# Projection terms in another order, unpadded attention, a later choice of rows, last loads in pieces

### Which function is being tuned?

```python
h = rmsnorm(x, norm_mix)
p = split_cols(h @ w_in)                      # q, k, v, gates of all mixers, merge gates
o_a, o_b, o_c = nsa_mixer(p, ...), hgrn2_mixer(p, ...), gla_mixer(p, ...)
proj = jnp.einsum('nbtw,nwd->nbtd', branches, w_branch)
x = x + jnp.sum(sigmoid(merge_gate) * proj, axis=0) @ w_out
h = rmsnorm(x, norm_ffn)
# route each row to one of 4 groups, then to 2 of its 8 experts
for each expert e:
    gate, up = jnp.split(h @ w_gate_up[e], 2)
    y += (silu(gate) * up * weight_of_row[:, e]) @ w_down[e]
x = x + y
```

### What does the change do?

- In the projections the loop over the three products is now outside the loop over the output parts, and the parts are taken so that successive matmuls write different banks.
- Keys and values of the attention are no longer padded: each head's product uses half the rows (scores) or half the columns (values) of TensorE's array. Both branches of a head pair go through the softmax as one unit of four; the positions of its steps change.
- In the expert stage the next rows are chosen after the transposes of gate and up, into `pj[1]` instead of `pj[0]`, and turned within the down product. ScalarE takes the sigmoid before it copies the rows.
- The last expert's weights are loaded in smaller pieces, each with a semaphore of its own.
- Around the router one half of the kept rows is written later, and TensorE has more filler transposes.

```diff
@@ -160,17 +160,19 @@
     hgb = at("hgb", [P, 4, T], o + 4 * K)
     st2 = at("st2", [P, 4, P], o + 8 * K)
     o += 11 * K
-    kz = at("kz", [P, 2, KV, T], o)
+    kz = at("kz", [P, 2, T], o)
+    sb1 = at("sb1", [P, 2, 1024], o + 2 * K)
     wbuf = at("wbuf", [P, 4, T], o); o += 4 * K
-    vz = at("vz", [P, TT, 2, KV, P], o)
+    vz = at("vz", [P, TT, 2, P], o)
     zb0 = at("zb0", [P, 4, T], o); o += 4 * K
     ax = at("ax", [P, 2, 32, 16], o)
+    am = at("am", [P, 2, 4, 4], o)
     sq = at("sq", [P, 6, T], o)
     zb1 = at("zb1", [P, 4, T], o); o += 4 * K
     vcb = at("vcb", [P, 4, P], o); o += 2 * K
     ptc = at("ptc", [P, TT, P], o); o += K
     STG = o - 3 * K
-    sb = at("sb", [P, 2, KV, T], o)
+    sb0 = at("sb0", [P, 2, KV * T], o)
     rr = at("rr", [P, 6, T], o)
     st = at("st", [P, 8, P], o + K)
     stg = at("stg", [P, 1024], STG)
...
@@ -334,6 +335,7 @@
     A0 = 26
     CM = A0 + 4
     AT0 = CM + 31
+    SOFT = 3
     HG0 = AT0 + 38
     GL0 = HG0 + 40
     NL = 8
@@ -486,14 +488,14 @@
 
             wu = [wr[:, u % 3, h, k * 512:k * 512 + w] for h in range(2)]
             if pan["kind"] == "n":
-                for tt in range(TT):
-                    for n, (ah, wh) in enumerate(((hi, hi), (lo, hi), (hi, lo))):
+                for n, (ah, wh) in enumerate(((hi, hi), (lo, hi), (hi, lo))):
+                    for tt in range(TT):
                         mm = pe.matmul(bank[:, tt * 512:(tt + 1) * 512], a_(ah, tt), wu[wh],
                                        start=first and n == 0, stop=last and n == 2)
             else:
-                for m in range({"q": 4, "t": 4, "t3": 3}[pan["kind"]]):
-                    rows_ = 48 if pan["kind"] == "t3" and m == 2 else P
-                    for n, (ah, wh) in enumerate(((hi, hi), (lo, hi), (hi, lo))):
+                for n, (ah, wh) in enumerate(((hi, hi), (lo, hi), (hi, lo))):
+                    for m in (0, 2, 1, 3) if pan["kind"] != "t3" else (0, 2, 1):
+                        rows_ = 48 if pan["kind"] == "t3" and m == 2 else P
                         lhs = wu[wh][:, m * P:m * P + rows_]
 
                         mm = pe.matmul(bank[0:rows_, m * T:(m + 1) * T], lhs, a_(ah),
...
@@ -693,10 +695,10 @@
         if c == 3:
             mm.then_inc(S("r_logit"), 1)
 
-    def stay_busy(pe, n):
+    def stay_busy(pe, n, place=None):
 
         for _ in range(n):
-            pe.transpose(pj[1][:, 0:P], C("ident"), C("ident"))
+            pe.transpose(pj[1][:, 0:P] if place is None else place, C("ident"), C("ident"))
 
     def rows_pe(pe):
         pe.wait_ge(S("ident_in"), 16)
...
     def nsa_zero_pool(pool):
         pool.wait_ge(S("h_lo"), KT)
-        pool.memset(kz[:], 0.0).then_inc(S("nsa_z"), 1)
-        pool.memset(vz[:], 0.0).then_inc(S("nsa_z"), 1)
         pool.memset(kcz[:], 0.0).then_inc(S("nsa_z"), 1)
-        pool.wait_ge(S("nsa_z"), 3)
+        pool.wait_ge(S("nsa_z"), 1)
         pool.memset(zr[:], 0.0).then_inc(S("nsa_zero"), 1)
 
     def nsa_turn_pe(pe):
...
         dve.memset(vcb[:], 0.0).then_inc(S("cmp_in"), 1)
         dve.wait_ge(S("cmp_in"), V("cmp_in") + 2)
 
...
@@ -935,56 +931,68 @@
     AU = [(tt, i, ty) for tt in range(TT) for i in range(4) for ty in range(2)]
     NAU = len(AU)
 
-    def att_scores(pe, m):
-        tt, i, ty = AU[m]
+    AN = NAU // 2
+
+    def sbv(n):
+
+        t_ = sb0[:] if n % 2 == 0 else sb1[:, :, 0:KV * T]
+        return t_.rearrange("p y (g k) -> p y g k", g=KV)
+
+    def att_scores(pe, n):
+        tt, i, _ = AU[2 * n]
         nk = P * (tt + 1)
-        if m == 0:
+        if n == 0:
             pe.wait_ge(S("cmp_sub"), V("cmp_sub") + 1)
             pe.wait_ge(S("cmp_ms"), V("cmp_ms") + 1)
-        if m >= 2:
-            pe.wait_ge(S("att_s"), 2 * (m - 1))
-        pe.matmul(px[m % 2][:, 0:2 * nk].rearrange("p (g k) -> p g k", g=2), pn[:, i, tt * P:(tt + 1) * P], kz[:, ty, :, 0:nk], start=True, stop=True).then_inc(S("att_scores"), 1)
-
-    def att_soft1(dve, link, m):
-        tt, i, ty = AU[m]
+        else:
+            pe.wait_ge(S("att_s"), 2 * n)
+        for g in range(KV):
+            r = slice(g * HD, (g + 1) * HD)
+            mm = pe.matmul(px[g][:, 0:2 * nk].rearrange("p (y k) -> p y k", y=2), pn[r, i, tt * P:(tt + 1) * P], kz[r, :, 0:nk], start=True, stop=True)
+        mm.then_inc(S("att_scores"), 1)
+
+    def att_soft1(dve, link, n):
+        tt, i, _ = AU[2 * n]
         nk = P * (tt + 1)
-        dve.wait_ge(S("att_scores"), m + 1)
-        if m >= 2:
-            dve.wait_ge(S("att_turned"), m - 1)
-        dist = C(f"dist{tt}")
+        dve.wait_ge(S("att_scores"), n + 1)
+        if n >= 2:
+            dve.wait_ge(S("att_turned"), 2 * n - 2)
+        dist = over(C(f"dist{tt}"), 1, [P, 2, nk])
         for g in range(KV):
-            dve.scalar_tensor_tensor(sb[:, m % 2, g, 0:nk], dist, -SLOPES[g * 4 + i], px[m % 2][:, g * nk:(g + 1) * nk], ALU.mult, ALU.add).then_inc(S("att_s"), 1)
-        dve.wait_ge(S("att_s"), 2 * (m + 1))
-        dve.tensor_reduce(am[:, m % 2, 0:2], sb[:, m % 2, :, 0:nk], AX.X, ALU.max, negate=True).then_inc(S("att_max"), 1)
-
-    def att_exp(act, m):
-        tt, i, ty = AU[m]
+            dve.scalar_tensor_tensor(sbv(n)[:, :, g, 0:nk], dist, -SLOPES[g * 4 + i], px[g][:, 0:2 * nk].rearrange("p (y k) -> p y k", y=2), ALU.mult, ALU.add).then_inc(S("att_s"), 1)
+        dve.wait_ge(S("att_s"), 2 * (n + 1))
+        dve.tensor_reduce(am[:, n % 2, 0, :].rearrange("p (y g) -> p y g", y=2), sbv(n)[:, :, :, 0:nk], AX.X, ALU.max, negate=True).then_inc(S("att_max"), 1)
+
+    def att_exp(act, n):
+        tt, i, _ = AU[2 * n]
         nk = P * (tt + 1)
-        act.wait_ge(S("att_max"), m + 1)
-        for g in range(KV):
-            act.activation(sb[:, m % 2, g, 0:nk], sb[:, m % 2, g, 0:nk], ACT.Exp, bias=am[:, m % 2, g:g + 1],
-                           accum_out=am[:, m % 2, 2 + g:3 + g]).then_inc(S("att_exp"), 1)
-
-    def att_soft2(dve, link, m):
-        tt, i, ty = AU[m]
+        act.wait_ge(S("att_max"), n + 1)
+        for ty in range(2):
+            for g in range(KV):
+                at_ = 2 * ty + g
+                act.activation(sbv(n)[:, ty, g, 0:nk], sbv(n)[:, ty, g, 0:nk], ACT.Exp, bias=am[:, n % 2, 0, at_:at_ + 1],
+                               accum_out=am[:, n % 2, 1, at_:at_ + 1]).then_inc(S("att_exp"), 1)
+
+    def att_soft2(dve, link, n):
+        tt, i, _ = AU[2 * n]
         nk = P * (tt + 1)
-        dve.wait_ge(S("att_exp"), 2 * (m + 1))
-        link(dve.reciprocal(am[:, m % 2, 4:6], am[:, m % 2, 2:4]))
-        g0 = 8 * (1 + ty) + i
-        link(dve.tensor_tensor(am[:, m % 2, 6:8], am[:, m % 2, 4:6], gate[:, tt, g0:g0 + 5:4], ALU.mult))
-        for g in range(KV):
-            dve.tensor_scalar(sb[:, m % 2, g, 0:nk], sb[:, m % 2, g, 0:nk], am[:, m % 2, 6 + g:7 + g], None, ALU.mult).then_inc(S("att_p"), 1)
+        dve.wait_ge(S("att_exp"), 4 * (n + 1))
+        link(dve.reciprocal(am[:, n % 2, 2, :], am[:, n % 2, 1, :]))
+        g3 = gate[:, tt, 8:24].rearrange("p (y g i) -> p y g i", y=2, g=KV)[:, :, :, i]
+        link(dve.tensor_tensor(am[:, n % 2, 3, :].rearrange("p (y g) -> p y g", y=2), am[:, n % 2, 2, :].rearrange("p (y g) -> p y g", y=2), g3, ALU.mult))
+        p3 = sbv(n)[:, :, :, 0:nk]
+        dve.tensor_tensor(p3, p3, am[:, n % 2, 3, :].rearrange("p (y g) -> p y g", y=2).unsqueeze(3).to_broadcast([P, 2, KV, nk]), ALU.mult).then_inc(S("att_p"), 1)
 
     def att_turn(pe, m):
         tt, i, ty = AU[m]
-        pe.wait_ge(S("att_p"), 2 * (m + 1))
+        pe.wait_ge(S("att_p"), m // 2 + 1)
         if m == 0:
             pe.wait_ge(S("cmp_ptc"), V("cmp_ptc") + 1)
         if m >= 1:
             pe.wait_ge(S("att_pt"), m)
         for g in range(KV):
             for kt in range(tt + 1):
-                mm = pe.transpose(px[2][:, (g * 2 + kt) * P:(g * 2 + kt + 1) * P], sb[:, m % 2, g, kt * P:(kt + 1) * P], C("ident"))
+                mm = pe.transpose(px[2][:, (g * 2 + kt) * P:(g * 2 + kt + 1) * P], sbv(m // 2)[:, ty, g, kt * P:(kt + 1) * P], C("ident"))
         mm.then_inc(S("att_turned"), 1)
 
...
-        for g in range(KV):
-            for kt in range(tt + 1):
-                mm = pe.matmul(dst, vz[:, kt, ty, g, :], pt[:, g * 2 + kt, :], start=False,
-                               stop=ty == 1 and g == 1 and kt == tt)
+        for kt in range(tt + 1):
+            for g in range(KV):
+                r = slice(g * HD, (g + 1) * HD)
+                mm = pe.matmul(px[3][r, 0:P], vz[:, kt, ty, r], pt[:, g * 2 + kt, :], start=False,
+                               stop=ty == 1 and kt == tt)
         mm.then_inc(S("att_pv"), 1)
...
-    for m in range(NAU + 4):
-        pos = AT0 + 2 * m
-        if m < NAU:
-            put("pe", pos, att_scores, m)
-            put("dve", pos, att_soft1, m)
-            put("act", pos + LAG, att_exp, m)
-        if 1 <= m <= NAU:
-            put("dve", pos, att_soft2, m - 1)
-        if 2 <= m < NAU + 2:
-            put("pe", pos, att_turn, m - 2)
```

(102 more changed lines are left out.)

2 lines of the change are left out of this document (1 added, 1 removed).

### Where does the old version spend its time?

The page is one execution under the profiler, slowest core; times in us unless marked ns, Lnnn a source line. Parts: engine busy times, 40 slices in busy tenths (PEclk is TensorE's granted clock), DMA queues, the critical chain, the costliest instruction groups (busy, mean ns, idle before and its releaser), DMA issues.

```text
span 1685.2 us, 26245 instructions
## 1 busy us (share of the span) xinstructions
PE 1361.3 (81%) x10746; PEld 886.3 (53%) x10746; DVE 587.9 (35%) x1090; ACT 510.2 (30%) x832; POOL 604.5 (36%) x468
## 2 busy tenths in 40 slices
PE   8999999999999999998676666667575666667674
PEld 8998887888887788874332222222232222222232
DVE  1561334457647534115323131222223131322322
ACT  5443554543463466433111110101011110101011
POOL 6876976687897898850000000000000000000000
PEclk9999999999999999999989788889989788888888
DMA  9844554544455498948999999999999999999996
GB/s 326 232 158 144 200 176 163 175 163 150 150 184 189 133 316 310 349 188 369 423 434 428 433 433 432 431 432 432 430 432 435 429 432 433 431 432 432 432 429 278
DMA packets 97989, 546.81 MB, mean 324 GB/s; under 512 B 20052, under 2 KB 22664, under 8 KB 84360
## 3 DMA queue, kind: packets, MB, share of 16 engines
q1 hardware_dynamic: 97672, 545.93, 80.8%
q10 hardware_dynamic: 256, 0.03, 0.0%
HBM read 537.53 MB, written 8.39 MB: 324 GB/s over the span
## 4 chain that ended last, share of the span: by engine, by line
PE 50%; DMA 41%; DVE 4%; ACT 2%; issue 1%; POOL 1%; SPq 1%; DVEq 0%; ACTq 0%
DMA ring<-in_w_gate_up 40%; PE pj L491 25%; PE px L1756 11%; PE pj L499 7%; PE px L1223 1%; DMA ring<-in_w_in 1%; POOL wr L455 1%; PE pj L1777 1%; DVE st L1237 1%; DVE zb L1189 1%; PE px L1016 1%; DVE wbuf L1158 1%; PE px L946 1%; PE px L819 0%; ACT h L1637 0%
## 5 line engine op out<-in xcount | busy, mean ns | idle before, releaser
L455 POOL TENSOR_TENSOR wr<-ring,wr 128x512 fp32r<-128x512 f32 (+1 forms) x458 | 600.7, 1337 | 140.1 <-ACT wr L450 134.6
L1756 PE MATMUL px<-ring,xt 128*32 128x256 f32 x4000 | 305.7, 468 | 215.9 <-DMA ring<-in_w_gate_up 208.2
L491 PE MATMUL pj<-wr,hr 128*128 128x512 f32 x1920 | 452.8, 393 | 0.8 <-issue 0.6
L491 PEld LDWEIGHTS pj<-wr,hr 128*128 128x128 f32 x1920 | 355.9, 188 | 77.9 <-issue 4.0
L450 ACT ACTIVATE wr<-ring 128x512 fp32r<-128x512 f32 (+1 forms) x464 | 278.8, 622 | 230.5 <-PE pj L491 165.6
L1756 PEld LDWEIGHTS px<-ring,xt 128*32 128x32 f32 x4000 | 144.1, 130 | 386.6 <-DMA ring<-in_w_gate_up 253.7
L1645 ACT ACTIVATE xg<-pj 128x512 f32<-128x512 f32 x32 | 19.1, 598 | 608.4 <-PE pj L1709 608.4
L1777 PE MATMUL pj<-ring,act_t 128*32 128x512 f32 x1024 | 141.9, 704 | 51.0 <-DVE act_t L1927 49.2
L1935 DVE TENSOR_TENSOR x_sb<-x_sb,px 128x512 f32<-128x512 f32 x128 | 84.7, 683 | 177.0 <-PE px L1734 177.0
L1921 DVE COPY gu<-px 128x256 f32<-128x256 f32 x32 | 13.6, 425 | 367.9 <-PE px L1756 367.9
L499 PE MATMUL pj<-hr,wr 128*128 128x256 f32 x1104 | 137.4, 284 | 3.4 <-POOL wr L455 2.0
(11 more groups left out here) (346 smaller groups left out, 988.4 us busy)
## 6 DMA issues: line engine op xcount, KB each, us to landing
ring<-in_w_gate_up SPq DMA_DIRECT2D x59, 4096.0 KB, 23.7
ring<-in_w_down SPq DMA_DIRECT2D x31, 4096.0 KB, 23.8
ring<-in_w_in SPq DMA_DIRECT2D x41, 2048.0 KB, 8.0
ring<-in_w_out SPq DMA_DIRECT2D x8, 2048.0 KB, 9.3
ring<-in_w_gate_up SPq DMA_DIRECT2D x7, 2048.0 KB, 7.2
ring<-in_w_branch SPq DMA_DIRECT2D x8, 1024.0 KB, 7.1
gsb<-gates_d SPq DMA_DIRECT2D x12, 512.0 KB, 6.6
ring<-in_w_branch SPq DMA_DIRECT2D x8, 512.0 KB, 6.4
```

The source lines that it names most:

```text
L455: e.tensor_tensor(half(lo), src, half(hi).bitcast(F32), ALU.subtract).then_inc(S(done), 1)
L491: mm = pe.matmul(bank[:, tt * 512:(tt + 1) * 512], a_(ah, tt), wu[wh], start=first and n == 0, stop=last and n == 2)
L1756: mm = pe.matmul(px[1][c * 32:(c + 1) * 32, 0:256], xt[:, j, s_ * 32:(s_ + 1) * 32], cols[:, :, c % 2 * 2:c % 2 * 2 + 2], start=s_ == 0 an ...
```

### What were the times without the change?

| | before |
|---|---|
| median time | 1684.63 us (1684.53 to 1687.33) |
| the profiled execution: time, span | 1687.02 us, 1685.2 us |
| TensorE busy | 1361.3 us (81%) |
| GpSimd, VectorE, ScalarE busy | 604.5, 587.9, 510.2 us |
| DMA moved | 546.81 MB, mean 324 GB/s |
| mean granted TensorE clock | 0.928 |
| 60 to 710 us: TensorE busy | 642.9 of 650 us |
| 750 to 1600 us: TensorE busy, DMA share | 572.0 of 850 us, 0.99 |
| 1600 to 1685.2 us: TensorE busy, DMA share | 52.2 of 85.2 us, 0.83 |
| chain that ended last: TensorE, DMA | 50%, 41% |

### What did the forecast say?

TensorE was taken to bound the kernel up to about 700 us, the experts' weights after that. Projections 26, attention 7, tail 4 and router 1 make 38, less 3 for new waits 35, so 1650 us, range 1628 to 1675.

### What happened to the run time?

Change in run time: -0.48%.

The kernel became a little faster: 1679.42 us median (1678.06 to 1681.76, ten runs) against 1687.01 us for the kernel before on the same chip (ten runs). The ratio is 0.9952 with a 95% interval of 0.9941 to 0.9964, about 8 us. That is the forecast direction and a fifth of the forecast gain; 1650 us, and the whole range up to 1675, were too low. The 1684.63 us in the table further up is the median of the first three of those ten runs of before. The profiled execution has a span of 1676.7 us against 1685.2.

What follows compares the result with a forecast made beforehand.

Steps and rivals of the forecast that it cites:

- Projections, 26 us: Projection matmuls: most of the 13 to 15 ns excess comes from rewriting the same bank; 40 us at most, 26 counted.
- The range, up to 1675 us: Whole kernel: measured time expected between 1628 and 1675 us around the forecast of 1650 us.
- a bank that costs nothing: Projections: the case without the bank term, about 1673 us; the term itself was given two chances in three.
- Attention, 10 us on TensorE of which 7 counted: Attention's score and value products: array halves run together, 0.43 us off each, 5 + 5 = 10 us, 7 counted.
- Tail, 4 us: Last expert: loading in pieces takes half of 6.58 us off, later row choice about 2; down weights then end the wait.
- The router's start, 1 us: Around the router, at the start of the expert stage: the changed start may give 1 us.
- New waits, 3 us: Attention: TensorE waits newly on the larger softmax units, 3 us subtracted from the summed gain.
- the strongest way to slower (1690 us): Attention: banks cost no waits and double-sized softmax makes TensorE wait some 2 us in each of eight pairs; slower 0.04.
- Where the time is decided: Whole kernel: TensorE bounds up to about 700 us, then the experts' weights; inside the expert stage only the tail counts.

### Why was the prediction wrong?

**The main cause of the outcome** is that the largest part of the change does nothing. The order of the projection products, alone in the kernel before, took 1689.3 against 1686.8 us, ratio 1.0007 (0.9994 to 1.0019), and the products kept their pace of 226 to 227 ns from start to start. The 8 us that were gained come in three small parts of about equal size: the unpadded attention alone 0.17% (1684.8 against 1686.8), the start of the expert stage with the later choice of rows 0.14% (1686.2 against 1688.7), the last weights in pieces 0.15% (1686.1 against 1688.7).

- *Projections, 26 us: wrong, and this is the step that failed.* The prediction saw that a 512-column product takes 228 ns where 512 columns at 2.4 GHz are 213, and took 12 of the 13 to 15 ns for the price of writing the same bank twice, two chances in three. The starts in the kernel before lie 226 to 227 ns apart at every step in a run of 100, although one step in three already went to another bank. The same excess, 13 ns, stands on the 256-column products (120 ns for 107). So it doesn't depend on the bank, nor on the columns; with every step changing banks it was still 227. Records of plain float32 have less of it: 512 columns take 428 to 430 ns in the attention's norm, twice 213 and 2 to 4 more. What the 13 ns are, no run here tells: none changes the weight load before each product or the type alone. The Trainium skill ("TensorE: Matmul & The Clock Gate", Back-to-back issue gap) gives N/2.4 + 2.5 ns for a matmul by itself at full clock, 216 ns for 512 columns; the measured gap of these rounded-float products is 227, so the measurement decides.
- *The range, up to 1675 us: too narrow for its own chances.* One chance in three was left for a bank that costs nothing. The prediction put that case at about 1673 us, but that leaves out its own 3 us of new waits: 7 for the attention, 4 for the tail and 1 for the router less 3 are 9 us, so about 1676, outside the range. That the measured 8 us come close to those 9 is luck: of the 7 us for the attention 2.8 came, and the 3 us of waits didn't. The sum also started from 1684.6 us, the median of three runs of before, where all ten have 1687.0.
- *Attention, 10 us on TensorE of which 7 counted: right mechanism, mis-sized; it measured 2.8.* The score products did get shorter, by 3.2 us, and the value products by 1.9. They don't run at half time: the four 512-column score records of a head pair took 1.06 us from first start to the next product, not 0.85, and an eight-record value product 0.59, not 0.43; the four-record ones gained nothing (0.37 us both times). And the work beside them on the whole array grew by 2.3 us. With only the value products unpadded the kernel took 1685.9 us, the same as before (1686.8, ratio 1.0003), with 1.95 us off the value products and 2.0 us on their neighbours. What the prediction left out is the change between whole and half array: going in, the record ahead holds TensorE 0.20 us instead of 0.11, and coming out, the last half-array record holds it 0.20 instead of 0.03. So all of the gain is the scores'.
- *Tail, 4 us: right in the trace, 2.3 to the end of the span.* From the landing of the last gate and up weights to the last combination the full change took 11.65 us instead of 15.66. With only the last weights in pieces it is 12.71 and the time 2.5 us less. As forecast, the down weights' own landing then ends the wait. The forecast missed that 1.7 us are lost behind it: from the last combination to the end the full change takes 12.9 us, before 11.2. All three kernels with the new start of the expert stage (more filler transposes, half of the kept rows written later) show this (12.9 to 13.2), the five others 11.2. The three traces have a second 16 KB transfer of instructions among the output writes, the five have one before them and no second, and the writes take 5.0 and 6.1 to 6.2 us to land instead of 3.9 and 4.7. In the three the writes end with one 4 KB packet at a time for 1.6 to 2.0 us, where all the packets of before have ended. That fits one DMA engine held up by the instruction transfer of 0.9 to 1.8 us. That the longer code brings the transfer there, and that it is what slows the writes, is argued and not tested.
- *The router's start, 1 us: too small, and the wrong part.* The new start alone gave nothing (1688.4 against 1686.8 us, ratio 1.0012, 0.9999 to 1.0026): its trace gains 1.9 us up to the last combination and loses the 2.0 us behind it that were just named. With the later choice of rows it gave 2.4 us; the prediction had counted that part only at the tail. In the first item ScalarE copied the next rows before it took the sigmoid, and TensorE waited. With the choice of rows placed in that wait TensorE stays busy and its granted clock at 1.00, where it fell to 0.78 with the start alone. The trace of the full change shows 4.6 us less between the first choice of rows and the last landing of gate and up weights, and all of it is made in the first 100 us: 421 GB/s were loaded there instead of 401, 2.0 MB more, and behind them both traces load at 432. That the ring's slots come free sooner when TensorE runs at full clock is the reading, argued from the order of the traces. Kernels with the old start and order spread over 4.5 us there, by the clock that their first products met, so how much of the 4.6 is the change's and how much chance stays open.
- *New waits, 3 us: none.* The larger softmax units, also the strongest way to slower (1690 us), kept TensorE waiting nowhere: no idle time stands before any product of the attention, and between 240 and 360 us TensorE was busy 117.2 us, before 117.15.
- *Where the time is decided: right.* TensorE until 750 us, then the weight stream. What the attention gave stood almost unchanged at the first choice of rows (2.96 us in the trace with the attention alone, after 2.89 behind the attention).

### What carries over to other kernels?

Before a per-instruction excess is put down to a cause, look at single starts in the trace: if the suspected condition changes within the run of instructions and the gaps don't, it isn't the cause. Here that look would have cost nothing and spared three quarters of the forecast. Splitting the array for small products that stand between whole-array ones pays only if it saves clearly more than the two switches, here about 0.09 us going in and 0.17 coming out: an eight-record value product still got shorter, a four-record one didn't. Half-array products put next to each other would share the switches; no run here tried it. In a stage bound by a weight stream, look for time where the queue falls short of its full rate, here in the first 100 us, and in what is left to do after its last landing.

### What did the runs show of the hardware that was not expected?

- Rounded-float products had a constant excess of 13 ns over their columns, for 256 and 512 columns alike, at full clock, with or without a change of bank.
- A switch between whole and half array showed as longer gaps on both sides: with the value products alone halved, 0.74 us over 8 compressed-value products, 0.66 us over the transposes and 0.62 us over the projection products.
- The profiled executions of kernels with the same code up to the attention began it anywhere from 201.5 to 206.6 us, and then took the same 126.6 us for it within 0.02. Single traces can't carry differences of 2 or 3 us unless they are read stretch by stretch.
- An 890 us weight stream differed by 5.5 us between eight traces, and nearly all of it arose in its first 100 us (399 to 421 GB/s); behind them every trace ran at 432 GB/s.
- Two more microseconds at the end went with one more 16 KB instruction transfer among the output writes: in all three kernels with the new start of the expert stage, in none of the five others.
